# DeltaNet weights: keys and values in one transfer of 2 KB rows, constants behind them, and another order of steps

**Trace summary.** How to read it: one execution, slowest core, us unless ns; L and a number is a source line. 1 busy time by engine, 2 the same in 40 slices (tenths; PEclk the granted TensorE clock), 3 DMA queues, 4 the chain that set the end, 5 groups by cost and what they waited for, 6 DMA issues and landing times.

```text
span 1685.4 us, 30583 instructions; the slowest of 8 cores (1671.6 to 1685.4 us)
## 1 busy us (share of the span) xinstructions
PE 1539.1 (91%) x11988; PEld 960.5 (57%) x11988; DVE 1146.5 (68%) x2355; ACT 1183.3 (70%) x2280; POOL 328.4 (19%) x478
## 2 busy tenths in 40 slices
PE   1789899889888898999989999999999999999998
PEld 1466676667676676444456655564455555655554
DVE  1979989898989997334442433326687776877775
ACT  3678887988888878556789999994544443644443
POOL 4343323333323425100030000201030000100000
PEclk9889988999999989999999999999999999999999
DMA  9610220112010005333290000406896113532221
GB/s 225 116 60 1 76 76 1 38 39 76 1 51 1 27 1 98 83 94 96 73 158 16 2 2 1 89 1 192 216 191 156 69 65 101 113 95 76 76 76 63
DMA packets 61108, 126.05 MB, mean 75 GB/s; under 512 B 19976, under 2 KB 32264, under 8 KB 58916
## 3 DMA queue, kind: packets, MB, share of 16 engines
q1 hardware_dynamic: 34436, 78.96, 14.8%
q0 software_dynamic: 26528, 45.14, 14.4%
HBM read 110.69 MB, written 34.60 MB: 86 GB/s over the span
## 4 chain that ended last, share of the span: by engine, by line
PE 54%; DVE 21%; ACT 16%; DMA 5%; issue 2%; POOL 2%; SPq 0%; DVEq 0%; ACTq 0%; POOLq 0%
PE ffps L72 25%; DVE acc L84 6%; PE coreps L72 6%; ACT PT L111 5%; PE pO L72 5%; PE dfps L72 5%; PE slot L72 4%; PE projps L72 3%; DVE MR L80 3%; PE dfv L72 3%; DVE uacc L84 3%; ACT E L111 2%; ACT MR L111 2%; DVE acc L88 2%; PE wops L72 1%
## 5 line engine op out<-in xcount | busy, mean ns | idle before, releaser
L111 ACT ACTIVATE uacc<-ffps,pp_s 128x384 f32<-128x384 f32 (+1 forms) x264 | 165.2, 635 | 241.8 <-PE ffps L72 206.3
L111 ACT ACTIVATE PT<-slot 128x1024 bf16<-128x1024 f32 (+1 forms) x304 | 278.4, 1035 | 11.7 <-PE slot L72 10.9
L84 DVE SCALAR_TENSOR_TENSOR uacc<-ffps,pp_s,uacc 128x384 f32<-128x384 f32 (+1 forms) x528 | 270.7, 565 | 19.5 <-ACT uacc L111 19.5
L72 PE MATMUL projps<-xnT,wbuf 128*128 128x512 bf16 x768 | 196.5, 404 | 15.3 <-DMA wbuf<-w_in 14.1
L84 DVE SCALAR_TENSOR_TENSOR acc<-stg,pp_s,acc 128x512 f32<-128x512 f32 x240 | 190.5, 808 | 1.0
L72 PE MATMUL coreps<-MR,L 128*128 128x256 f32 (+3 forms) x896 | 153.5, 295 | 33.3 <-DVE MR L80 7.8
L111 ACT ACTIVATE MR<-coreps 128x256 fp32r<-128x256 f32 (+1 forms) x320 | 135.4, 444 | 41.9 <-DVE MR L80 19.6
L72 PE MATMUL pO<-Vd,PT 128*128 128x129 bf16 x1744 | 155.4, 223 | 6.6 <-DVE PT L80 2.5
L72 PE MATMUL ffps<-Wd,act 128*128 128x512 bf16 x704 | 155.3, 381 | 3.1 <-DVE act L80 3.1
L72 PE MATMUL ffps<-hnT,wup 128*128 128x386 bf16 (+2 forms) x1056 | 156.0, 309 | 1.5 <-DVE uacc L84 1.5
L72 PEld LDWEIGHTS coreps<-MR,L 128*128 128x128 f32 (+2 forms) x896 | 117.9, 187 | 58.2 <-DVE MR L80 13.8
(11 more groups left out here) (259 smaller groups left out, 2683.8 us busy)
## 6 DMA issues: line engine op xcount, KB each, us to landing
out<-ht SPq DMA_DIRECT2D x48, 512.0 KB, 3.5
ht<-out SPq DMA_DIRECT2D x32, 512.0 KB, 3.6
xt<-xl SPq DMA_DIRECT2D x24, 512.0 KB, 3.7
xs<-xnT SPq DMA_DIRECT2D x8, 1024.0 KB, 5.0
wbuf<-w_in POOLq DMA_DIRECT2D x56, 128.0 KB, 13.9
xr<-xl POOLq DMA_DIRECT2D x11, 512.0 KB, 7.6
Wd<-w_down POOLq DMA_DIRECT2D x22, 256.0 KB, 14.6
wup<-w_up POOLq DMA_DIRECT2D x16, 352.0 KB, 35.0
```

Source lines behind the costliest of these rows:

```text
L72: return self.on(self.engine.matmul(*a, **k), last)
L84: return self.on(self.engine.scalar_tensor_tensor(*a, **k), last)
L111: return self.on(self.engine.activation(*a, **k), last)
```

**Starting point.**

| | before |
|---|---|
| median of 3 runs | 1688.59 us |
| the profiled execution's own time | 1686.96 us |
| span of its slowest core (core 4) | 1685.4 us |
| spans of the 8 cores | 1671.6 to 1685.4 us |
| mean granted TensorE clock by core | 0.961 to 0.967 |
| TensorE busy | 1539.1 us (91%) |
| VectorE busy | 1146.5 us (68%) |
| ScalarE busy | 1183.3 us (70%) |
| GpSimd busy | 328.4 us (19%) |

**Computes.**

```python
def rms_norm(x, w):
    xf = x.astype(jnp.float32)
    y = xf * lax.rsqrt(jnp.mean(xf * xf, axis=-1, keepdims=True) + EPS)
    return (y * w.astype(jnp.float32)).astype(x.dtype)
...
    # D_MODEL 1024, BATCH 4, SEQ 4096, 4 DeltaNet heads of 128, conv of 4 taps, chunked gated delta rule
        proj = rms_norm(h, norm1_w[l]) @ w_in[l]
        dq, dk, dv, dz, da, db, fq, fk, fv = jnp.split(proj, IN_SPLITS, axis=-1)

        qkv = jax.nn.silu(causal_dwconv(jnp.concatenate([dq, dk, dv], axis=-1), dn_conv_w[l]))
        cq, ck, cv = jnp.split(qkv, (DN_QK, 2 * DN_QK), axis=-1)
        q_a = l2_norm(cq.reshape(B_, S_, DN_HEADS, DN_HEAD_K))
        k_a = l2_norm(ck.reshape(B_, S_, DN_HEADS, DN_HEAD_K))
        v_a = cv.reshape(B_, S_, DN_HEADS, DN_HEAD_V)
        ...
        o_a = gated_delta_rule(q_a, k_a, v_a, g_a, beta_a).astype(h.dtype)
        o_a = rms_norm(o_a, dn_norm_w[l]) * jax.nn.silu(dz.reshape(B_, S_, DN_HEADS, DN_HEAD_V))
        ...
        o_b = diff_attention(q_b, k_b, v_b, lam)
        ...
        mix = jnp.concatenate([o_a.reshape(B_, S_, DN_V), o_b.reshape(B_, S_, DF_V)], axis=-1)
        h = h + mix @ w_out[l]
        # then the feed-forward part: up, causal conv of 3 taps, silu(gate) * up, down
```

**Modification.** The key and value columns of the DeltaNet weights, two transfers of 512 columns for each block of 128 rows, become one of 1024 columns with one semaphore; the same is done for the weights of the other heads, which are loaded later. Their issue waits for x block 1 rather than block 2. SyncE waits for them before it issues the constants `cf`, `cb` and `pval`, and with that before everything behind those in its program (x blocks from 4 on, the halo rows). The scheduler's numbers change: `hold`, the latencies of the first loads, some entries of `SPEED`, all of `SHIFT` and `SPREAD`, so that the order of the DeltaNet steps on every engine is another. No engine's instruction is added.

```diff
-    plan = Plan({"proj": 2, "core": 6}, 746.282155)
+    plan = Plan({"proj": 2, "core": 6}, 497.140194)
...
-    for w, late in (("g", 12000), ("k", 21500), ("v", 30000), ("q", 39000), ("z", 47000)):
+    for w, late in (("g", 12000), ("kv", 24000), ("q", 36000), ("z", 44000)):
         step(("wdn", w), "sp", 1, -20, late=late)
...
-        step(("xl", b), "sp", 100, at, [("xn", x_before(b))] if b >= 5 else [], late=4500 if b > 4 else (6000, 10000, 12000, 14000, 24000)[b])
+        step(("xl", b), "sp", 100, at, [("xn", x_before(b))] if b >= 5 else [], late=4500 if b > 7 else (6000, 11000, 13500, 17000, 30500, 23000, 18500, 19000)[b])
...
-    SHIFT = {"E1": 3.5273050, "E2": 0.5981657, ...
-    SPREAD = {0: (-6.0236770, 7.2615438), 1: (-2.2963582, 3.1269642)}
+    SHIFT = {"E1": 0.5910928, "E2": -1.3793692, ...
+    SPREAD = {0: (-4.2171013, 2.6248798), 1: (-3.5863407, 4.7025014)}
...
         if w in "kv" and wdn_first[w] == (tt, cc):
-            P.wait_ge(wdn_in[w], 16 * 8)
+            P.wait_ge(wdn_in["kv"], 16 * 8)
...
     def pool_wdn(w, k):
-        c0, n = {"q": (0, 512), "k": (512, 512), "v": (1024, 512), "z": (1536, 512)}[w]
+        c0, n = {"q": (0, 512), "kv": (512, 1024), "z": (1536, 512)}[w]
         G.dma_start(out=Wdn[:, k * 2056 + c0:k * 2056 + c0 + n], in_=w_in[k * 128:(k + 1) * 128, c0:c0 + n]).then_inc(wdn_in[w], 16)
...
-        G.wait_ge(*x_loaded(2))
-        for w in "kvqz":
+        G.wait_ge(*x_loaded(1))
+        for w in ("kv", "q", "z"):
             for k in range(8):
                 pool_wdn(w, k)
         pool_dn()
...
         SP.dma_start(out=pp[:], in_=pp_d[:, :]).then_inc(pp_in, 16)
+        SP.wait_ge(wdn_in["kv"], 16 * 8)
         SP.dma_start(out=cf[:], in_=cf_d[:, :]).then_inc(const_in, 16)
         SP.dma_start(out=cb[:, 128:2336], in_=cb_d[:, 128:2336]).then_inc(const_in, 16)
         SP.dma_start(out=pval[:], in_=pval_d[:, :]).then_inc(const_in, 16)
```

More of the change, by code:

```diff
@@ L572, in build_program @@
             at = 4 * tt - 4.7 + 3.0 * i / len(chains)
-            ahead = ([("pj", tt, chains[i - 1])] if i else [("gb", tt)]) + [("wdn", "qkvz"[cc // 4])]
+            ahead = ([("pj", tt, chains[i - 1])] if i else [("gb", tt)]) + [("wdn", ("q", "kv", "kv", "z")[cc // 4])]
             if cc in ZC:
@@ L716, in kind_of @@
         return key[0] + str(key[2]) if key[0] in ("q", "ma", "mb", "ra", "rb", "le", "re") else key[0]
-    SHIFT = {"E1": 3.5273050, "E2": 0.5981657, "L0": 0.2632847, "M0": -3.5788553, "O": -2.0237562, "R0": 2.3252838, "S": -2.1108535, "Sb": 2.9488455, "Su": -7.1190676, "V": -1.5840154, "W": 1.7839462, "X": -0.5403390, "cs": -7.1142968, "dt": -7.0993530, "eb": 0.1301818, "fr": 2.0378038, "g": 5.9445249, "g6": 1.7750277, "gb": -8.1751872, "gbl": -4.8325691, "gbt": -1.3550949, "ge1": -2.0386940, "ge2": -2.2958803, "gsp": 0.8205012, "hE": -8.3731145, "hO": -5.2851358, "hc": 1.4971454, "hca": -7.3216004, "hcb": -0.7308281, "hi": 9.2619087, "hin": 0.2481041, "hk": -4.6139009, "hln": 6.7294798, "hmix": 1.6644818, "hmu": 11.1979086, "hnm": 13.2543749, "ho": -10.7994870, "ho2": 8.4825687, "ho_": 7.8781640, "hol": -4.6775481, "hon": 2.2460365, "hor": 0.8576420, "hpj": 4.6260064, "hq2": -6.7263321, "hqd": 0.9731700, "hqs": -2.1339881, "hr": 3.5767120, "hrx": -2.0722623, "hrz": -3.3849198, "hsi": 3.7040000, "hsq": 3.0304522, "hxT": 4.1280966, "hxa": -3.4005741, "hxb": -0.4729800, "hxc": -10.7414925, "hxl": -6.3530353, "hxn": -1.0809063, "hzs": -8.0676790, "in": -3.1884359, "kd": 0.4531619, "kk": -7.3018209, "lb": -1.5787256, "le": 0.9987342, "mT": -3.3925686, "ma": -1.4502759, "mb": 0.2557359, "me": 1.4059682, "mix": -0.8555007, "mk": 0.7539579, "nb": 1.8427908, "nk": -3.3980512, "nl": -5.1321880, "o2": 6.8860039, "ol": -9.5843529, "on": 1.9638944, "or": 4.8416921, "pa": 2.0423094, "pb": -3.8459389, "pc": -10.8402085, "pd": -2.4241845, "pf": -5.0868977, "pj": 0.0510307, "q": -1.5454334, "qd": 6.4137762, "qk": 1.6929432, "r2": 11.2144001, "ra": -5.7198206, "rb": -4.5303845, "re": -6.9463814, "ro": 1.9290826, "rz": -3.4197754, "si": 0.0201891, "sk": 1.0329713, "sq": 1.5885458, "st": -0.4959902, "sx": 4.3990043, "sy": 3.1674736, "t0": 0.5654713, "t1": -1.9091260, "t2": -0.6803879, "t3": -0.5638145, "tc": 9.3318864, "vT": 0.4268367, "vb": 0.5815956, "vn": 2.3330347, "vt": -0.6768459, "wdn": -9.0799653, "xT": 1.4802486, "xl": 1.9354693, "xln": -0.5230379, "xn": 1.6636005, "xnT": 2.1963653, "xrs": -0.1956870, "xs": 11.5245535, "zs": 1.0637986}
@@ L719, in build_program @@
-    SPREAD = {0: (-6.0236770, 7.2615438), 1: (-2.2963582, 3.1269642)}
+    SHIFT = {"E1": 0.5910928, "E2": -1.3793692, "L0": 0.0195271, "M0": 0.6061381, "O": -0.2122456, "R0": 2.1046973, "S": -1.8021556, "Sb": 1.5979148, "Su": -1.0948755, "V": -1.4996474, "W": 0.0208568, "X": 0.1457522, "cs": -0.6325791, "dt": 1.8754591, "eb": 0.2610698, "fr": 0.6219224, "g": 1.9301537, "g6": 2.6703262, "gb": -2.4502619, "gbl": 0.8870817, "gbt": 1.2101351, "ge1": -3.6174722, "ge2": 1.0510626, "gsp": -1.3988954, "hE": -3.5532106, "hO": -0.2147845, "hc": 2.3968441, "hca": -0.2810609, "hcb": -1.6362710, "hi": -0.6871113, "hin": -0.8975244, "hk": 0.4077779, "hln": 3.0987972, "hmix": 1.1789549, "hmu": 2.0855465, "hnm": -2.8087160, "ho": -1.9774735, "ho2": 0.2174749, "ho_": 0.0435776, "hol": -4.2547982, "hon": -0.7949509, "hor": -1.6365354, "hpj": 2.4779870, "hq2": 1.7571690, "hqd": -1.5279384, "hqs": -1.4654032, "hr": -2.6632443, "hrx": -2.5369856, "hrz": -0.5771581, "hsi": -0.2766943, "hsq": -0.1796697, "hxT": -2.5660525, "hxa": -0.0163345, "hxb": -1.0609769, "hxc": 2.0223952, "hxl": 1.5294774, "hxn": 4.4119858, "hzs": 5.8091954, "in": 0.5586166, "kd": -0.2141166, "kk": -0.0157358, "lb": 0.5585995, "le": -0.4329343, "mT": -0.0386475, "ma": -0.9959036, "mb": 0.6378334, "me": 1.2912037, "mix": -0.4547711, "mk": 2.7413313, "nb": 0.3041653, "nk": -1.7468586, "nl": 0.7586316, "o2": 1.1297396, "ol": 2.6838600, "on": 0.2458744, "or": 0.5699803, "pa": -0.4411318, "pb": -0.2435267, "pc": -0.0815513, "pd": -3.7315801, "pf": 0.3549794, "pj": -0.4602935, "q": 0.1485629, "qd": -0.3949331, "qk": -0.5673325, "r2": 0.7251800, "ra": -0.4854736, "rb": -1.9012942, "re": 0.1951881, "ro": -0.1314790, "rz": -3.7271014, "si": 0.1132502, "sk": 1.1980685, "sq": 1.1146010, "st": 1.5497171, "sx": 0.8048329, "sy": -1.5240046, "t0": 0.6051811, "t1": -0.1932448, "t2": -0.2074556, "t3": 0.0373043, "tc": 1.7277013, "vT": 0.4600675, "vb": -2.0941136, "vn": -0.0236192, "vt": 0.3849386, "wdn": -0.0399174, "xT": -1.5665843, "xl": -2.4790007, "xln": 0.6254529, "xn": -0.4840471, "xnT": -1.3042525, "xrs": 1.1863592, "xs": 1.9965356, "zs": -4.9026952}
@@ L735, in build_program @@
     on = {e: tally("dn_" + e, plan.order[e]) for e in ("pe", "act", "dve", "pool")}
-    wdn_in = {w: sem("wdn_in_" + w) for w in "gkvqz"}
+    wdn_in = {w: sem("wdn_in_" + w) for w in ("g", "kv", "q", "z")}
     wdn_first = {}
@@ L796, in df_walk @@
                 turn((n - 8) // 4)
-    wdf_in = {w: sem("wdf_in_" + w) for w in ("k", "v", "q")}
+    wdf_in = {w: sem("wdf_in_" + w) for w in ("kv", "q")}
     pos_in = sem("pos_in")
@@ L1434, in pe_df_proj @@
         if n == 0:
-            P.wait_ge(wdf_in["k"], 16 * 8)
+            P.wait_ge(wdf_in["kv"], 16 * 8)
         if (tt, cc) == (1, 0):
@@ L1462, in pe_df_values @@
         if b == 0:
-            P.wait_ge(wdf_in["v"], 16 * 8)
+            P.wait_ge(wdf_in["kv"], 16 * 8)
         if b >= 2:
@@ L2642, in pool_wdn @@
     def pool_wdn(w, k):
-        c0, n = {"q": (0, 512), "k": (512, 512), "v": (1024, 512), "z": (1536, 512)}[w]
+        c0, n = {"q": (0, 512), "kv": (512, 1024), "z": (1536, 512)}[w]
         G.dma_start(out=Wdn[:, k * 2056 + c0:k * 2056 + c0 + n], in_=w_in[k * 128:(k + 1) * 128, c0:c0 + n]).then_inc(wdn_in[w], 16)
     def pool_wdf(w, k):
-        c0 = {"k": 512, "v": 1024, "q": 0}[w]
-        G.dma_start(out=Wdf[:, k * 1536 + c0:k * 1536 + c0 + 512], in_=w_in[k * 128:(k + 1) * 128, 2056 + c0:2056 + c0 + 512]).then_inc(wdf_in[w], 16)
+        c0, n = {"q": (0, 512), "kv": (512, 1024)}[w]
+        G.dma_start(out=Wdf[:, k * 1536 + c0:k * 1536 + c0 + n], in_=w_in[k * 128:(k + 1) * 128, 2056 + c0:2056 + c0 + n]).then_inc(wdf_in[w], 16)
     LAST_PJ = ("pj", 7, tile_chains(7)[-1])
     def pool_dn():
-        after = [(w, k) for w in "kvq" for k in range(8)]
+        after = [(w, k) for w in ("kv", "q") for k in range(8)]
         for n, (kind, *i) in enumerate(plan.order["pool"]):
@@ L2658, in pool_dn @@
                 for w, k in after[:3]:
-                    if after[0] == ("k", 0):
+                    if after[0] == ("kv", 0):
                         G.wait_ge(*done(*LAST_PJ))
@@ L2664, in pool_dn @@
         for w, k in after:
-            if (w, k) == ("k", 0):
+            if (w, k) == ("kv", 0):
                 G.wait_ge(*done(*LAST_PJ))
```

**After the run.** The edit cost 1.3% of the run time.

The change makes the kernel slower: 1715.62 us, the median of 4 runs (1706.92 to 1758.94), against 1689.67 us for the kernel before in 4 runs beside it. The ratio is 1.0131, with a 95% interval of 1.0096 to 1.0166. A few runs of either kernel in which the cores of a die stood out at a lower clock are in these medians and not in the ratios.

What follows compares the result with a forecast made beforehand. The prediction took the start of the DeltaNet stage to be bound by transfers, and VectorE to be nearly always busy after it. 1688.6 - 5 (start) - 2 (order) = 1681.6 us, predicted as 1682, range 1670 to 1693.

Steps and rivals of the forecast that it cites:

- Keys and values land at 26 to 32 us, and the first projection starts there, some 10 us earlier: Start of the DeltaNet stage: 1024 packets of 2 KB, 7 to 13 us, replace 2048 packets, 13.8 us of all engines.
- Constants land at about 39 us, and the first tap follows them there, a gain of 5 us: Start of the stage: constants issued after the weights, near 29 + 10 us; VectorE's first tap moves from 44.15 to about 39.
- A change of the start survives through the stage, as VectorE is busy 93%: From 200 to 300 us VectorE is busy 92.78 of 100, so the gain survives if the order feeds it as before.
- The order is worth 2 us, with either sign possible: Remaining 500 us of the stage: new order put at 2 us gain, bounded by VectorE's idle 7%.
- The way to slower, x blocks late and VectorE idle for 2% more, 1694 us: Tile 1's x blocks land behind the constants; order idles VectorE 2% over 500 us; 10 less 5 us; slower had chance 0.15.
- The 10 us for the order: In the slower case, the new order leaves VectorE idle 2% more over 500 us, a cost of 10 us.

**Why the prediction was wrong.**

The prediction said 1682 us (1670 to 1693), a gain of 5 us at the start and 2 us from the order. The kernel took 1715.62 us. The main cause is double, and each half was isolated: the new loads alone cost 0.52% (1.0035 to 1.0069), about 9 us, and the new order alone 0.64% (1.0041 to 1.0088), about 11 us; together 1.0116 of the 1.0131. In the new loads it is the first convolution tap that comes late, behind transfers that SyncE's wait holds back; in the new order it is the same steps taking longer, at a lower granted clock and with more idle time on VectorE. The two are not independent: the new order waits for a later transfer than the old one, so the whole change is 11.8 us late at the first tap, and the new loads with the old order 5.7 us.

**Keys and values land at 26 to 32 us, and the first projection starts there, some 10 us earlier: nearly right.** The first projection began between 30.0 and 33.2 us by core (median 32.2, against 39.2 before), so 7 us were gained and not 10. The size of a packet had the smaller part in it (2 KB packets took 173 ns, where 1 KB ones took 98); the larger part is that the constants and later x blocks no longer moved beside them. With SyncE's wait removed and the merged rows kept, the first projection began at 43.6 us: TensorE waited 17.1 us for its first weights on one core, where with the old loads, and the same new order, it waited 11.4 us.

**Constants land at about 39 us, and the first tap follows them there, a gain of 5 us: wrong, and the first step that failed.** On the slowest core the constants released VectorE at 42.05 us, 3 us late (median of 8 cores 43.4); the estimate put 10 us on their transfer where its own row had 12.1. The first tap came at 54.34 us, as ScalarE first had to square the halo rows `xh` (20 rows of x that are loaded apart), which landed only at 52.61 us. The prediction named the wait of VectorE ahead of the first tap and did not do the same for ScalarE, whose copy feeds that tap. SyncE's wait stands ahead of its whole remaining program, so it delays x blocks and halo rows too. In either order ScalarE has one of these ahead of its first copy: the old order waited 22.60 us for an x block (new loads alone: first tap at 49.2 us), the new one for the halo rows. With the halo rows issued ahead of the wait the first tap was back at 44.4 us: no loss there, and no gain, as the constants still set it. The kernel's time came back by less than the tap's 10.9 us: 1.0104 of before instead of 1.0131, with intervals that overlap, and 1692.9 instead of 1699.6 us in the mean span of the cores (before: 1679.5). So the late start is shown as a cost by the new loads alone, and its size in the whole change is known only roughly.

**A change of the start survives through the stage, as VectorE is busy 93%: borne out, with the other sign.** With the new loads alone the first tap was 5.7 us late, the last tap of tile 0 was 7.8 us late, and the last taps of tiles 2 to 7 were 6.9 to 7.1 us late.

**The order is worth 2 us, with either sign possible: wrong in sign and five times too small.** With the old loads and the new order the start was 1.3 us early and the stage ended 10.1 us late (691.2 against 681.1 us). The new order's granted clock from 60 us to there was 0.906, against 0.921 (medians of 8 cores). On the cores whose matmul records are complete (six of each kernel), TensorE was busy 8.3 us longer up to the end of the stage (571.4 to 579.7) and idle 2.2 us longer (109.3 to 111.5), so most of the 10 us are the same TensorE work done more slowly. VectorE was idle 114.5 us instead of 99.9 (medians), and ScalarE loaded its function table twice more, at 1.28 us each. To size this, the end of the stage was fitted over the 8 cores of each of six kernels (the four of old or new loads and order, the whole change without SyncE's wait, and the whole change with the halo rows ahead of it) against the first tap, the order, and lost clock, which is (1 - granted clock) times the stretch from 60 us to the end of the stage. A late tap costs 0.90 us a microsecond, lost clock 0.56, and the new order 5.3 us beside them. For core 5 of the whole change that is 0.90 x 10.9 + 0.56 x 19.0 + 5.3 = 25.8 us; it measured 24.6 us. So the loss beyond a core's late start is clock and order, in shares that vary by core: the lost clock was 45 to 71 us by core after the change and 46 to 52 before, and the metric takes the slowest core. This split is a fit, not an isolated measurement. What it is in the new order that lowers the clock, and what makes up the 5.3 us, stays open.

**The way to slower, x blocks late and VectorE idle for 2% more, 1694 us:** the late transfers were named and no time was put on them, and the gain of 5 us at the start was kept in the sum. The 10 us for the order are what it measured alone, 10.1 us at the end of the stage, with VectorE idle for 2.1% more of the stage; the prediction held them for the unlikely case.

**What to carry to other kernels.**

A wait placed in a DMA queue delays everything that is issued after it: before adding one, list for each engine the first instruction that needs any of these transfers, in that engine's own order, and follow each to the step that sets the pace. Merging two loads also merges their deadlines: here the first projection needed the keys alone and, without SyncE's wait, started 5.7 us later for it. An order made with a model of the steps' durations can run at another granted clock on the chip (0.906 against 0.921 here), and more unevenly across the cores, so compare the clock of all cores over the stage, and the slowest one above all.

**What the runs showed of the hardware.**

The granted clock was lower where TensorE had less to do. With half of the projections' matmuls left out, 768 to 384 of them, the clock of core 0 fell from 0.93 to 0.85 between 60 and 200 us and from 0.92 to 0.86 between 200 and 400, and the kernel took 1.0013 of before. The granted clock of a stretch is a mean of two levels, 1.2 and 2.4 GHz; the clock records of both kernels hold no values but 0.5 and 1.0. Eight projection matmuls took 3.60 us at the start, after TensorE had sat idle for 4 us, and 1.89 us at 601.87 us in the kernel before, within a busy stretch. The Trainium skill, page "TensorE: Matmul & The Clock Gate", section "What's actually happening", says that "the default state is throttled, and activity releases the throttle"; the trace agrees, with 0.85 where less was asked of TensorE against 0.93. So in this stage, where TensorE waits for short steps of the other engines, half of the projections' work was free, and leaving it out brought nothing; how much of that is the clock's doing was not isolated.

Two cores with the same program can also lie 18 us apart in one execution: with the halo rows issued ahead of the wait, one took 1705.1 us at a granted clock of 0.948 and another 1687.3 us at 0.965, with first taps 0.1 us apart. That the clock is the cause was not isolated; over 48 cores the end of the stage moved by 0.56 us for each microsecond of lost clock.
